# Sample block compression from sums and differences of neighbouring chunks

**Profile.** How to read it: one execution, slowest core, us unless ns; L and a number is a source line. 1 busy time by engine, 2 the same in 40 slices (tenths; PEclk the granted TensorE clock), 3 DMA queues, 4 the chain that set the end, 5 groups by cost and what they waited for, 6 DMA issues and landing times. The chain is left out here.

```text
span 1219.9 us, 20957 instructions
## 1 busy us (share of the span) xinstructions
PE 1173.0 (96%) x7934; PEld 763.1 (63%) x7934; DVE 458.9 (38%) x1193; ACT 395.7 (32%) x926; POOL 301.8 (25%) x418
## 2 busy tenths in 40 slices
PE   8999999999899999899999999999998999999998
PEld 4676676577687773455445667565557868686643
DVE  2333333000255641244222213666753363635510
ACT  4111111111366630222212324665653342434200
POOL 1666665000000000068433002554540000000000
PEclk9999999999999999999999999999999999999899
DMA  7333334486120699325678953202009757545801
GB/s 272 138 138 138 148 141 171 174 286 224 49 96 2 245 389 350 106 103 173 217 251 317 394 148 119 85 2 70 2 1 239 211 143 206 157 152 148 198 23 52
DMA packets 85885, 197.61 MB, mean 162 GB/s; under 512 B 9834, under 2 KB 37402, under 8 KB 84634
## 3 DMA queue, kind: packets, MB, share of 16 engines
q1 hardware_dynamic: 85786, 196.27, 48.1%
HBM read 185.56 MB, written 73.28 MB: 212 GB/s over the span
## 5 line engine op out<-in xcount | busy, mean ns | idle before, releaser
L466 PE MATMUL bank<-region,la_hT 128*128 128x512 f32 x640 | 284.4, 600 | 0.8 <-DMA region<-in_a_w_in 0.8
L466 PEld LDWEIGHTS bank<-region,la_hT 128*128 128x128 f32 x640 | 173.2, 275 | 94.4 <-issue 43.8
L1429 PE MATMUL bank<-region,lb_oT 128*128 128x512 f32 (+1 forms) x448 | 185.7, 569 | 0.4 <-DVE lb_oT L268 0.4
L1429 PEld LDWEIGHTS bank<-region,lb_oT 128*128 128x128 f32 x448 | 83.4, 190 | 86.9 <-issue 83.0
L1737 PE MATMUL bank<-cs_chunks_turned,region 128*128 128x252 f32 x512 | 121.8, 383 | 3.2 <-DVE cs_chunks_turned L1802 2.3
L1737 PEld LDWEIGHTS bank<-cs_chunks_turned,region 128*128 128x128 f32 x512 | 93.7, 192 | 17.2 <-DVE cs_chunks_turned L1802 4.5
L1802 DVE COPY cs_chunks_turned<-bank 64x512 f32<-64x512 f32 x64 | 43.7, 683 | 69.0 <-PE bank L1721 68.8
L1804 ACT ACTIVATE cs_chunks_turned<-bank 64x512 f32<-64x512 f32 x64 | 37.9, 593 | 95.0 <-PE bank L1721 94.8
L545 POOL TENSOR_TENSOR pa_swapped<-pa_normed,pa_tables 128x256 f32<-128x256 f32 (+1 forms) x60 | 50.1, 854 | 68.0 <-DVE pa_normed L560 68.0
L2148 POOL TENSOR_SCALAR ab_probs<-ab_probs,ab_rec,lb_gates 128x128 f32<-128x128 f32 (+3 forms) x96 | 58.0, 619 | 33.7 <-DVE ab_rec L2194 33.6
L500 ACT ACTIVATE pa_squares<-bank 128x512 f32<-128x512 f32 (+1 forms) x30 | 16.0, 533 | 150.4 <-PE bank L466 142.8
(11 more groups left out here) (345 smaller groups left out, 1784.8 us busy)
## 6 DMA issues: line engine op xcount, KB each, us to landing
region<-in_a_w_in SPq DMA_DIRECT2D x9, 2048.0 KB, 8.0
out_new_dil_s<-in_cache_dil SPq DMA_DIRECT2D x8, 2032.0 KB, 13.1
region<-in_cache_dil SPq DMA_DIRECT2D x13, 1024.0 KB, 12.8
region<-in_b_w_in SPq DMA_DIRECT2D x6, 2048.0 KB, 7.8
lb_qp<-in_cache_nsa_paged SPq DMA_DIRECT2D x32, 256.0 KB, 4.4
region<-in_cache_nsa_paged SPq DMA_DIRECT2D x32, 256.0 KB, 4.3
sb_sel_keys<-in_cache_nsa_paged SPq DMA_DIRECT2D x64, 128.0 KB, 3.4
sb_sel_values<-in_cache_nsa_paged SPq DMA_DIRECT2D x64, 128.0 KB, 4.4
```

Source lines behind the costliest of these rows:

```text
L466: ins = nc.tensor.matmul(U[u.v % 3][:, :], permuted(hT[:, k, :], u.g, u.t), W[:, u.c % 2, k, :], start=(k == 0), stop=(k == KC - 1))
L1429: ins = nc.tensor.matmul(U[u.v % 3][:, 0:n], hT[:, k, u.t * P:(u.t + 1) * P], weight_rows(u, k), start=(k == 0), stop=(k == KC - 1))
```

**Timings so far.**

| engine | busy us | share of span |
|---|---|---|
| TensorE (PE) | 1173.0 | 96% |
| TensorE weight load (PEld) | 763.1 | 63% |
| VectorE (DVE) | 458.9 | 38% |
| ScalarE (ACT) | 395.7 | 32% |
| GpSimd (POOL) | 301.8 | 25% |

**Reference program.**

```python
def compress_rows(x, pe, w1, w2):            # x [N, Tk, KH, Dh]
    n_cmp = (Tk - CMP_LEN) // CMP_STRIDE + 1 # 63 blocks of 1024 past positions
    n_chunk = n_cmp + CMP_RATIO - 1          # 64 chunks
    chunks = x[:, :n_chunk * CMP_STRIDE].reshape(N, n_chunk, CMP_STRIDE, KV_HEADS_B, HEAD_DIM)
    w1r = w1.reshape(CMP_RATIO, CMP_STRIDE, HEAD_DIM, CMP_HIDDEN)
    proj = jnp.einsum('ncjkd,rjde->rncke', chunks, w1r)
    hid = jnp.einsum('jd,jde->e', pe, w1)
    for r in range(CMP_RATIO):
        hid = hid + proj[r, :, r:r + n_cmp]
    return jnp.einsum('ncke,ed->nckd', jax.nn.silu(hid), w2)
```

**Modification.** In the sample stage alone, the chunks are split into even and odd ones. With W0 and W1 the two halves of `w1`, and e and o the even and odd chunks, block 2i is W0 e[i] + W1 o[i] and block 2i+1 is W0 o[i] + W1 e[i+1]. Both are written as (W0+W1) o[i] plus W0 (e[i] - o[i]) or W1 (e[i+1] - o[i]). GpSimd makes the differences (the first in place) and W0+W1; TensorE makes three groups of eight products with 128 columns; ScalarE copies the shared product to SBUF and VectorE adds it to the other two before silu. W0+W1 and the second differences lie in the SBUF of `S.x`, whose four prompt tiles are written to DRAM at the start of the projection stage and read back after the output weights.

```diff
+    def fast_products(self, pe, y, quarter):
+        nc, m = self.S.nc, self.m
+        kv = y % 2
+        chunks = self.chunksT[:, y % 2, :, :, :].rearrange("p k m (q i) -> p k m q i", q=2)
+        for i in range(6 * quarter, 6 * quarter + 6):
+            part, mm = divmod(i, 8)
+            if part == 0:
+                w, x = self.w1_sum[:, kv, mm, :], chunks[:, :, mm, 1, :]
+            elif part == 1:
+                if mm == 0:
+                    pe.wait_ge(m["diff"], 4 * y + 3)
+                w, x = self.w1[:, kv, 1, mm, :], self.second_diff[:, y % 2, :, mm, :]
+            else:
+                if mm == 0:
+                    pe.wait_ge(m["diff"], 4 * y + 4)
+                w, x = self.w1[:, kv, 0, mm, :], chunks[:, :, mm, 0, :]
+            at = (0, 2 * P, P)[part]
+            ins = nc.tensor.matmul(self.hidden_bank(y)[:, at:at + P], w, x, start=(mm == 0), stop=(mm == 7), skip_group_check=True)
+        if quarter == 3:
+            ins.then_inc(m["hm"], 1)
+
+    def differences(self, pool, y):
...
+        if y >= 2:
+            pool.wait_ge(m["hm"], y - 1)
+        for j in range(2):
+            for e in range(2):
+                pool.wait_ge(self.s_ev[e], 4 * y + 2 * j + 2)
+            half = self.chunksT[:, y % 2, 2 * j:2 * j + 2, :, :].rearrange("p k m (q i) -> p (k m) q i", q=2)
+            later = self.second_diff[:, y % 2, 2 * j:2 * j + 2, :, :].rearrange("p k m i -> p (k m) i")
+            nc.gpsimd.tensor_tensor(later[:, :, 0:31], half[:, :, 0, 1:32], half[:, :, 1, 0:31], ALU.subtract).then_inc(m["diff"], 1)
+            pool.wait_ge(m["diff"], 4 * y + 2 * j + 1)
+            nc.gpsimd.tensor_tensor(half[:, :, 0, :], half[:, :, 0, :], half[:, :, 1, :], ALU.subtract).then_inc(m["diff"], 1)
+
+    def keep_odd(self, act, y):
+        m = self.m
+        act.wait_ge(m["hm"], y + 1)
+        if y:
+            act.wait_ge(m["pre"], y)
+        self.S.nc.scalar.activation(self.odd[:, :], self.hidden_bank(y)[:, 0:P], ACT.Copy).then_inc(m["odd"], 1)
+
+    def join(self, dve, y):
...
+        self.S.nc.vector.tensor_tensor(out, src, odd, ALU.add).then_inc(m["pre"], 1)
...
     def act_step(self, act, y):
...
-            for x in range(4 * y, 4 * y + 4):
+            for x in range(4 * y, 4 * y + 3):
                 self.copy_out(act, x, 1)
+        if 1 <= y < 2 * nI + 1:
+            self.keep_odd(act, y - 1)
+        if y < 2 * nI:
+            self.copy_out(act, 4 * y + 3, 1)
...
     def dve_step(self, dve, y, keys=True):
...
-            for x in range(4 * y, 4 * y + 4):
+            for x in range(4 * y, 4 * y + 3):
                 self.copy_out(dve, x, 0)
+        if 1 <= y < 2 * self.nI + 1:
+            self.join(dve, y - 1)
+        if y < 2 * self.nI:
+            self.copy_out(dve, 4 * y + 3, 0)
...
-                    else:
+                    elif 2 * pair + 5 == NB + 1:
                         load_output_weights()
+                        for t in range(TILES):
+                            sp.dma_start(S.x[:, t, :], A["scratch_x"][t * P:(t + 1) * P, :]).then_inc(S.s_x_back, 16)
                     load_rows(2 * pair + 2, "values")
...
                     C.copy_out(dve, 4 * y + 1, 0)
                     weigh_win(behind_masks[y])
+                    C.join(dve, y - 1)
                     C.copy_out(dve, 4 * y + 2, 0)
                     C.copy_out(dve, 4 * y + 3, 0)
```

More of the change, by code:

```diff
@@ L124, in constants @@
     return np.ascontiguousarray(np.concatenate(flat, 1)), where
-LASTING = (["s_const", "s_ident", "s_gain_rows", "pa_w_front", "aa_first_masks", "s_copy", "s_page_table", "pa_vout", "pb_rows_out", "pb_win_out", "pb_sample_rows_out", "oa_stored", "ob_stored",
+LASTING = (["s_x_spilled", "s_x_back", "s_const", "s_ident", "s_gain_rows", "pa_w_front", "aa_first_masks", "s_copy", "s_page_table", "pa_vout", "pb_rows_out", "pb_win_out", "pb_sample_rows_out", "oa_stored", "ob_stored",
             "pa_w0", "pa_w1", "pb_w0", "pb_w1", "pb_w_last", "cmp_w", "cmp_small", "cp_pages0", "cs_pages0", "cs_pages1", "oa_w", "ob_w"]
@@ L1192, in layer_a, with project_b_stage @@
         sample_a_stage(S, T, oT, W_out, ring, W)
-def project_b_stage(S, hT, W, QP, KT, ROWS, WINR, Z, GATES, T_rows, T_z, T, weights, pages, KC_P, VC_P):
+def project_b_stage(S, hT, W, QP, KT, ROWS, WINR, Z, GATES, T_rows, T_z, T, weights, pages, KC_P, VC_P, w1_sum):
     nc, A = S.nc, S.dram
@@ L1261, in project_b_stage @@
         HB_, SIDE = S.banks[6:8]
+        s_w1_sum = S.sem("pp_w1_sum")
         def landed(pe, it, s_pg):
@@ L1273, in _ @@
                     sp.dma_start(gains[:, i, :], A[name].broadcast_to((P, DH))).then_inc(s_gains, 16)
+                for t in range(TILES):
+                    sp.dma_start(A["scratch_x"][t * P:(t + 1) * P, :], S.x[:, t, :]).then_inc(S.s_spilled, 16)
                 sp.wait_ge(rows.s_ss, TILES + 1)
@@ L1574, in _ @@
                                                     n3[:, G * k2:G * (k2 + 1), :], gain, ALU.mult).then_inc(s_pl, 1)
+                pool.wait_ge(S.s_spilled, 16 * TILES)
+                pool.wait_ge(rows.s_turned, 2 * (TILES + 1))
+                pool.wait_ge(rows.s_ss, TILES + 1)
+                pool.wait_ge(S.lasting_sem("cmp_w"), 32)
+                for kv in range(2):
+                    nc.gpsimd.tensor_tensor(w1_sum[:, kv, :, :], w1[:, kv, 0, :, :], w1[:, kv, 1, :, :], ALU.add).then_inc(s_w1_sum, 1)
                 C.pool_program(pool)
@@ L1659, with __init__ @@
 class Compress:
-    def __init__(self, S, pfx, items, weights, pages, s_pg, landed, KC_T, VC, banks, ctx, head=0, extra=(None, None), make=None):
+    def __init__(self, S, pfx, items, weights, pages, s_pg, landed, KC_T, VC, banks, ctx, head=0, extra=(None, None), make=None, fast=None):
         def sb(name, shape):
@@ L1691, in __init__ @@
         self.s_w, self.s_pg = S.lasting_sem("cmp_w"), s_pg
-        names = ("tr", "hm", "hid", "w2", "sq", "ss", "ms", "rstd", "kn", "knt", "kc", "vc")
+        self.fast = fast is not None
+        if fast:
+            self.w1_sum, self.second_diff, self.odd = fast
+        names = ("tr", "hm", "hid", "w2", "sq", "ss", "ms", "rstd", "kn", "knt", "kc", "vc", "diff", "odd", "pre", "edge")
         self.m = {n: S.sem(pfx + n) for n in names}
@@ L1733, in hidden @@
             if moved > 0:
-                pe.wait_ge(m["hid"], moved)
+                pe.wait_ge(m["pre" if self.fast else "hid"], moved)
+        if self.fast:
+            self.fast_products(pe, y, quarter)
+            return
         for rm in range(4 * quarter, 4 * quarter + 4):
@@ new lines, in differences @@
+    def differences(self, pool, y):
+        nc, m = self.S.nc, self.m
+        if y == 0:
+            nc.gpsimd.memset(self.second_diff[:, :, :, :, 31:32].rearrange("p b k m o -> p b (k m o)"), 0.0).then_inc(m["edge"], 1)
+            pool.wait_ge(m["edge"], 1)
+        if y >= 2:
[8 more added lines that the diff above has]
+            nc.gpsimd.tensor_tensor(half[:, :, 0, :], half[:, :, 0, :], half[:, :, 1, :], ALU.subtract).then_inc(m["diff"], 1)
@@ new lines, in keep_odd @@
+    def keep_odd(self, act, y):
[5 more added lines that the diff above has]
+    def join(self, dve, y):
+        m = self.m
+        dve.wait_ge(m["odd"], y + 1)
+        if y >= 2:
+            dve.wait_ge(m["w2"], y - 1)
+        out = self.hid[:, y % 2, :, :].rearrange("p k (i q) -> p q k i", q=2)
+        src = self.hidden_bank(y)[:, P:3 * P].rearrange("p (q k i) -> p q k i", q=2, k=KVH)
+        odd = self.odd[:, :].rearrange("p (k i) -> p k i", k=KVH).unsqueeze(1).broadcast_to((P, 2, KVH, 32))
+        self.S.nc.vector.tensor_tensor(out, src, odd, ALU.add).then_inc(m["pre"], 1)
@@ L1800, in copy_out @@
         dst = self.chunksT[a * DH:(a + 1) * DH, y % 2, 2 * j + k2, :, 0:n]
+        if self.fast:
+            src = self.turned_bank(x)[k2 * DH:(k2 + 1) * DH, :].rearrange("p (i q m) -> p m q i", q=2, m=8)
+            dst = dst.rearrange("p m (q i) -> p m q i", q=2)
         if k2 == 0:
@@ L1809, in silu @@
         nb = self.blocks(it)
+        if self.fast:
+            act.wait_ge(m["pre"], y + 1)
+            hid = self.hid[:, y % 2, :, 0:nb]
+            nc.scalar.activation(hid, hid, ACT.Silu, bias=self.pe_hid[:, kv:kv + 1]).then_inc(m["hid"], 1)
+            return
         act.wait_ge(m["hm"], y + 1)
@@ L1839, in pool_program @@
         nc, m = self.S.nc, self.m
+        if self.fast:
+            self.differences(pool, 0)
+            self.differences(pool, 1)
         for it in range(self.nI):
             nb = self.blocks(it)
+            if self.fast and it < self.nI - 1:
+                self.differences(pool, 2 * it + 2)
             pool.wait_ge(m["ss"], it + 1)
@@ L1848, in pool_program @@
                                     ALU.pow).then_inc(m["rstd"], 1)
+            if self.fast and it < self.nI - 1:
+                self.differences(pool, 2 * it + 3)
     def key_squares(self, dve, it):
@@ L2211, in _, with sample_b_stage @@
```

(18 more changed lines are left out.)

**Outcome.** The kernel now needs 1.1% less time.

The changed kernel took 1208.2 us (median of 4 executions, 1204.56 to 1209.25) against 1220.13 us before: a ratio of 0.9887, 95% interval 0.9871 to 0.9903. The profiled execution has a span of 1202.8 us and was the fastest of the four.

What follows compares the result with a forecast made beforehand. TensorE was taken to bound the sample compression: 29 us saved on products, less 8 us of new waits and 1 us for moving x, gives 20 us gained and 1201 us, range 1193 to 1213 us.

Steps and rivals of the forecast that it cites:

- the removed term: TensorE's products in the sample compression: 7.61 us a step becomes 5.78 us, 1.83 us off each of 16 steps, 29 us.
- GpSimd would fit: Sample compression: four differences a step, 4.2 to 7.8 us, mostly hidden beside about 8.9 us of TensorE work.
- The wait behind the joining add: Seven uninterrupted steps: VectorE's add before the step's last copy makes TensorE wait 0.5 us more in each.
- The interleaved steps: Three steps interleaved with softmax: 1 to 2 us of new TensorE wait each; with the seven uninterrupted steps, 8 us together.
- The sum: Whole kernel: 29 - 8 - 1 = 20 us gained.
- The detour of x: 2 MB of x go out beside a half-idle DMA but come back ahead of the last values; 1 us allowed.

**Why the prediction was right in direction and wrong in size.**

Predicted were 1201 us (1193 to 1213) and 20 us gained; measured were 1208.2 us against 1220.13 us, 12 us gained.

The main cause is the length of TensorE's row of products. A step of the sample compression went from 32 matmuls of 252 columns that start 0.212 us apart to 48 of 128 columns that start 0.112 us apart, 1.44 us less in each of 16 steps (1.37 us by whole steps), 22 to 23 us in all. With the old products put back among all of the change's additions, the kernel took 1223.36 us beside 1222.0 us for the kernel before, so nothing else of the change gains anything.

**The size of the removed term was wrong.** The prediction priced products by a group's busy time: 7.61 us a step before, and 0.241 us for a new product, scaled from the prompt's 32 products in 7.46 us; that gave 1.83 us a step, 29 us in all. Starts of instructions give 6.8 us a step before and 0.223 us a product, 5.36 us a step, and 23 us: the step of before was priced 0.8 us too high, the new one 0.4 us. Busy time counts the tail of each burst's last matmul, although the transposes behind it have started: in the trace of the kernel before, a burst of eight matmuls is shown as 1.87 us long, and the next instruction starts 1.70 us after the burst's start. A stretch at half clock in the profiled execution of before, at 920 us, lengthened its product group by another 1.6 us. The Trainium skill ("Perfetto Trace Analysis", section "Identifying the Most-Contended Engine") says that matmul busy share is not a good measure of how close a kernel is to its limit, because pipelined instructions look smaller in the trace. This case's numbers agree that it is no good measure, since busy time fell by 19.6 us and the starts by 23.0 us; but here the records look longer than what they cost, not smaller, as 1.87 us beside 1.70 us shows.

**That GpSimd would fit was right.** The prediction said that its differences run beside TensorE's products and don't hold them up. The four differences take 5.0 us of a step of 8.8 us, no wait of TensorE is put down to it, and where five products were left out of three steps outside the softmax, the time from one pair to the next fell by 3.1 us, from 53.76 to 50.69 us. A GpSimd that set the pace would have held it.

**The wait behind the joining add was right, and half as long as said.** The joining add is VectorE's addition of the shared product to the other two; it stands ahead of the copy that TensorE's next products need. I had put 0.5 us of new wait on seven uninterrupted steps, 3.5 us; the wait ahead of the products grew by 0.33 us in five of them (from 0.17 to 0.50 us in four), and by 0.17 us where the scores begin, 1.8 us together. With the add moved behind the copy it returned to 0.17 us and two steps took 16.86 us instead of 17.53 us. But a later wait of TensorE for ScalarE grew by 0.62 us, so the early steps gained 1.0 us in all; that kernel took 1205.3 us, at a clock of 0.993 to 0.997 where most executions of the changed kernel had 0.990.

**The interleaved steps gave back all, and for another reason than the one predicted.** Three of the 16 steps stand between a pair's scores and the transposes of its softmax. I expected 1 to 2 us of new wait in each from the joining add, 4.5 us together. In fact their end was already set by the softmax: from the last score products to the first transposes of the weighted softmax both kernels take 11.1 us, because VectorE masks and reduces the scores before it copies the step's first transposes; TensorE now waits 1.01 us for that copy and 0.49 us for one of ScalarE's. With five of the 24 products left out in each of these steps the first such stretch was still 11.1 us and the kernel no faster (1210.28 us, 0.9911 of the kernel before), while the same omission in three steps outside the softmax made it 1203.58 us (0.9851). These three steps keep none of their 1.44 us, 4.3 us together. That this lies close to the 4.5 us allowed is luck.

**The sum, redone.** 23.0 - 1.8 - 4.3 = 16.9 us (16.0 us with 1.37 us a step). Of the executions with a mean granted clock of 0.997, two of the changed kernel took 1203.2 and 1204.6 us, and eight of the kernel before 1220.4 to 1222.1 us: some 17 us apart, near the sum.

**What the prediction left out is the clock.** Six of eight executions of the changed kernel had a mean granted clock of 0.990 or 0.991 and took 1207.6 to 1209.8 us, 3 to 7 us above the other two. Of twenty executions of the kernel before on the chips of the experiments, three lay as low as 0.991 or 0.992, at 1224.0 to 1225.1 us. So the measured 12 us is the 17 us less about 5 us at half clock. In a second trace of the changed kernel, of an execution at 0.990, the stretches at half clock (1.2 of 2.4 GHz) are 3.4 or 6.8 us long, 23.9 us in all beside 6.8 us in the first trace. They lie behind TensorE's idle gaps of 0.8 to 1.6 us at the beginnings of stages and of the last pair. The Trainium skill ("TensorE: Matmul & The Clock Gate", section "What's actually happening") says that a clock gate follows how busy the array has been recently; the rows agree as far as each of these falls comes behind idle time, but the traces of three variants of the changed kernel also show a fall between 458 and 486 us with no gap above 0.2 us in the 8 us before it. Why the falls came more often with the changed kernel, at gaps that the kernel before has as well, stays open: none lay in the new 1.01 us gaps ahead of the softmax in either trace of the changed kernel.

**The detour of x was allowed 1 us, and no cost is seen.** Without writing the residual stream to DRAM and reading it back the kernel took 1207.71 us, with it 1209.17 us measured beside, and the intervals overlap almost wholly. In the traces the stretch with the writes took 226.3 to 226.5 us with them and 226.1 us without, all at full clock. At the start of the last pair all six traces with the new products have a new wait of TensorE, put down to nothing that the profile shows: 0.50 to 1.68 us with the reads, 0.43 us in the one trace without them. The prediction has no term for this wait; its cause, and whether the reads lengthen it, stay open.

**What to carry to other kernels.**

Price TensorE by the time from one start to the next, or from a burst's first start to the start of what follows, and not by a group's busy time: here that turned 23 us into 29 us, some 1.6 us of it through a stretch at half clock. Before crediting a saving to every repetition of a loop, look at each place where the repetition stands: of 16 equal steps, the three beside the softmax kept nothing. When work is added to an engine that also hands buffers to the bottleneck, look at every handover that the order of its work moves: putting one copy ahead of one add took 0.33 us off each of five waits, and added 0.62 us to a later one.

**What the runs showed of the hardware.**

```profile
734.76 1.61 PE L1737 MATMUL bank<-pb_work,region 128*128 128x124 f32 x13
```

So between 124 and 128 columns the spacing didn't follow the columns. The Trainium skill ("TensorE: Matmul & The Clock Gate", section "LDWEIGHTS (loading the stationary operand)") gives a weight load in ns as its columns divided by 1.2, an estimate of 107 ns for 128 columns, near this spacing. The trace's own records of these loads are 190 ns long each and overlap, and no run here changed the weights' width, so what sets the 0.112 us is not shown.

In one trace, leaving work out of TensorE's row made a stretch longer: with the gap at 2.13 us instead of 1.01 us the clock fell to half in two of three interleaved steps, and these took 12.2 us instead of 11.1 us.
